# Two modulation pieces a unit in the dense stage, two weight folds in the next stage, and the last residual tile's store awaited there

## The edit

Unit u's iteration on SyncE's queue now requests piece 2u-1 at its head and piece 2u at its end, in place of piece u-1 at its end; no piece is left after the loop. Folds 2 and 3 move from the end of `dense` to the first chunk of `cell`. The last residual tile is added into `up`, stored from there, and the store is awaited in `cell` before its first reuse of the buffer.

```diff
@@ dense, sync
                 for u in range(1, UNITS):
+                    if 2 * u - 1 < UNITS:
+                        modulation(2 * u - 1)
                     if u > 1:
                         if u + 1 < UNITS:
                             unit(u + 1)
...
-                    if u > 1:
-                        modulation(u - 1)
+                    if 2 * u < UNITS:
+                        modulation(2 * u)
                     if u == UNITS - 2:
                         next_inputs()
                 sp.wait_ge(u_lo, 2 * UNITS)
                 for k in range(2):
                     sp.dma_start(m.bridge[k][:], next_wov[2 + k]).then_inc(m.ahead_w, 16)
-                modulation(LASTU)
                 store(UNITS - 2)
-                store(UNITS - 1)
-                for j in range(2):
-                    sp.wait_ge(h_out[j], 16 * UNITS // 2)
+                sp.wait_ge(added, 2 * LASTU + 2)
+                sp.dma_start(h0[LASTU], up).then_inc(m.h0_out, 16)
+                sp.wait_ge(h_out[0], 16 * UNITS // 2)
+                sp.wait_ge(h_out[1], 16 * (UNITS // 2 - 1))
+                sp.wait_ge(m.ahead_w, 16 * 8)
@@ dense, vector
                 def fold(k):
-                    v.wait_ge(m.ahead_w, 16 * (6 if k < 2 else 8))
-                    raw = m.row[2 + k] if k < 2 else m.bridge[k - 2][:]
-                    tt(raw, raw, gate[:], ALU.mult).then_inc(folded, 1)
+                    v.wait_ge(m.ahead_w, 16 * 6)
+                    tt(m.row[2 + k], m.row[2 + k], gate[:], ALU.mult).then_inc(folded, 1)
...
-                        tt(ht[t % 2][:, cols], ht[t % 2][:, cols], up[:, cols], ALU.add).then_inc(added, 1)
+                        to = up if t == LASTU else ht[t % 2]
+                        tt(to[:, cols], ht[t % 2][:, cols], up[:, cols], ALU.add).then_inc(added, 1)
...
                 y(UNITS - 1)
-                for k in range(2, 4):
-                    fold(k)
                 residual(UNITS - 2)
                 residual(UNITS - 1)
-                v.wait_ge(folded, 4)
+                v.wait_ge(folded, 2)
@@ cell, sync
                 z(0)
+                sp.wait_ge(m.h0_out, 16)
                 residual(0)
@@ cell, scalar
                 def out_weight(k):
-                    if k >= 4:
-                        act.wait_ge(wo_gated, k - 3)
+                    if k >= 2:
+                        act.wait_ge(wo_gated, k - 1)
@@ cell, vector
                 def fold(k):
-                    v.wait_ge(wo_in[k % 4], 16)
+                    if k >= 4:
+                        v.wait_ge(wo_in[k % 4], 16)
                     tt(wo_raw[k % 4], wo_raw[k % 4], gate[:], ALU.mult).then_inc(wo_gated, 1)
...
-                        if 2 <= k < 6:
+                        if k < 6:
                             fold(k + 2)
```

More of the change, by code:

```diff
@@ L3430, in trunk @@
             m.gb = own.enter_context(nc.sbuf_tensor("gate_run", [P, MH, MC], F32))
+            m.h0_out = nc.alloc_semaphore(name="h0_out")
             m.causal = own.enter_context(nc.sbuf_tensor("causal", [P, MC], F32))
```

## What the kernel has to compute

```python
def adaln(c, w, b):
    m = jax.nn.silu(c.astype(F32)) @ w.astype(F32) + b.astype(F32)
    shift, scale, gate = jnp.split(m[:, None, :], 3, axis=-1)
    return shift, scale, gate
...
for layer in range(DEPTH):
    shift, scale, gate = adaln(c, ada_w[layer], ada_b[layer])
    hn = rmsnorm(h, norm_g[layer]) * (1.0 + scale) + shift
    y = ...          # layer 0: concatenate([y_s5, y_m]) @ w_out
    h = h + gate * y
```

## The kernel as it stood

| | us |
|---|---|
| time, median of 3 (lowest, highest) | 2918.24 (2913.65, 2924.16) |
| span of the profiled execution | 2912.6 |
| TensorE busy in it | 2751.5 (94%) |
| VectorE busy | 1605.7 (55%) |
| ScalarE busy | 1116.9 (38%) |
| GpSimd busy | 641.9 (22%) |
| TensorE idle before the cell's first matmul | 17.25 |
| the same gap on the clock of the trace | 1571.6 to 1588.8 |

### Its profile

One profiled execution on the slowest core, in us unless ns is written; L12 is line 12 of the kernel. 1 busy time (PEld: TensorE's weight loads), 2 busy tenths in 40 slices (PEclk: granted clock), 3 DMA queues, 4 the chain that ended last, 5 costly groups with the idle time before them and its releaser, 6 DMA issues. The chain is left out here.

```text
span 2912.6 us, 37785 instructions
## 1 busy us (share of the span) xinstructions
PE 2751.5 (94%) x13535; PEld 2203.0 (76%) x13535; DVE 1605.7 (55%) x3263; ACT 1116.9 (38%) x2417; POOL 641.9 (22%) x528
## 2 busy tenths in 40 slices
PE   5899999999999899899997899998999999899999
PEld 2777887888888678678886688876787787677777
DVE  5485771655666466553443666675534541466664
ACT  3611221222222233344431566664423331366664
POOL 0005661544455200022333000000000000133332
PEclk7899999999999999999998899999999999999999
DMA  8226447445445455688986566864223443623332
GB/s 275 93 69 153 153 139 165 141 139 150 145 149 151 159 177 197 222 279 266 283 275 188 161 185 185 214 184 152 73 68 110 121 129 116 188 87 110 109 113 69
DMA packets 482766, 461.90 MB, mean 159 GB/s; under 512 B 150452, under 2 KB 375052, under 8 KB 481164
## 3 DMA queue, kind: packets, MB, share of 16 engines
q1 hardware_dynamic: 379076, 353.98, 41.6%
q10 hardware_dynamic: 103504, 105.51, 10.8%
HBM read 289.36 MB, written 171.09 MB: 158 GB/s over the span
## 5 line engine op out<-in xcount | busy, mean ns | idle before, releaser
L3036 PE MATMUL a_pg<-a_hT,a_whl 128*128 128x512 f32 x640 | 256.8, 401 | 3.4 <-DVE a_whl L903 3.4
L3038 PE MATMUL a_pg<-a_hT,a_whl 128*128 128x512 f32 x640 | 251.5, 393 | 0.0
L3037 PE MATMUL a_pg<-a_hT,a_whl 128*128 128x512 f32 x640 | 251.2, 392 | 0.0
L909 PE MATMUL p_g<-hT,w_hl 128*128 128x512 f32 x512 | 212.8, 416 | 3.6 <-PEq L576 3.6
L855 PE MATMUL pg<-hT,w_hl 128*128 128x512 f32 x512 | 206.2, 403 | 7.2 <-DVE w_hl L903 7.2
L856 PE MATMUL pg<-hT,w_hl 128*128 128x512 f32 x512 | 201.6, 394 | 0.0
L857 PE MATMUL pg<-hT,w_hl 128*128 128x512 f32 x512 | 201.6, 394 | 0.0
L911 PE MATMUL p_g<-hT,w_hl 128*128 128x512 f32 x512 | 201.0, 392 | 0.0
L910 PE MATMUL p_g<-hT,w_hl 128*128 128x512 f32 x512 | 200.5, 392 | 0.0
L3036 PEld LDWEIGHTS a_pg<-a_hT,a_whl 128*128 128x128 f32 x640 | 121.6, 190 | 42.0 <-issue 12.8
L3038 PEld LDWEIGHTS a_pg<-a_hT,a_whl 128*128 128x128 f32 x640 | 121.2, 189 | 26.3
(11 more groups left out here) (566 smaller groups left out, 6992.1 us busy)
## 6 DMA issues: line engine op xcount, KB each, us to landing
s_wt<-s5w_d SPq DMA_DIRECT2D x64, 354.0 KB
w_raw<-in_ev_w_in SPq DMA_DIRECT2D x32, 512.0 KB, 5.6
s5w_d<-gate_sums SPq DMA_DIRECT2D x32, 512.0 KB, 3.1
vo_d<-e_stage ACTq DMA_DIRECT2D x64, 256.0 KB, 3.8
ada_w<-in_ada_w SPq DMA_DIRECT2D x32, 384.0 KB, 7.0
shared<-h_d SPq DMA_DIRECT2D x24, 512.0 KB, 4.1
a_raw<-in_od_w_in SPq DMA_DIRECT2D x38, 256.0 KB, 3.4
gate_sums<-h_d SPq DMA_DIRECT2D x18, 512.0 KB, 3.9
```

The costliest lines, as they stand in the source:

```text
L909: nc.tensor.matmul(out, w(0, k), x(0, k), start=(k == 0), stop=False)
L3036: mm(bank, w[:, 0, k, :], x[:, 0, k, :], start=(k == 0), stop=False)
L3037: mm(bank, w[:, 0, k, :], x[:, 1, k, :], start=False, stop=False)
L3038: last = mm(bank, w[:, 1, k, :], x[:, 0, k, :], start=False, stop=(k == KC - 1))
```

## Expected

TensorE was taken to bound the dense stage, with SyncE's in-order queue, at two pieces a unit, making its loads late. Sum: 2918 + 49 (late loads) - 13 (shorter drain) = 2954 us; predicted 2953, between 2934 and 2972.

## Measured

The edit cost 2.1% of the run time.

The changed kernel took 2978.78 us (median of 4, 2976.95 to 2982.72); the kernel before, on the same chip, 2917.48 us (2913.65 to 2924.16). The ratio is 1.0212 (95% interval 1.0198 to 1.0225): 61 us slower. The forecast had been slower, at 2953 us and at most 2972.

The account below looks back on a forecast made before the run.

Parts of the forecast that it names:

- The gap before the cell: Drain after the dense stage's last product: falls from 17.2 to about 4 us, 13 us gained on the path.
- That the units would be late and none of it won back: Dense stage: TensorE starts unit 9 at 1457 instead of about 1408, about 49 us late, with nothing won back afterwards.
- The turn of the queue: SyncE's queue in the dense stage: two modulation pieces a unit take 27 us against TensorE's 21.8.
- The pieces themselves: Modulation pieces in the dense stage: about 12.5 us each, estimated 14.5 with unit loads beside; two a unit 27 us.
- the first piece: Start of the dense stage: piece 0, requested at 1236.22, takes about 21 us.
- from the loads to the unit's first product: Dense stage, unit 9: TensorE starts 10 us after the late load.
- What would have made it harmless: Dense stage: pieces under 11 us each, two fitting a unit, only the drain counts: 2905 us; faster by over 0.3%: 0.09.

## Afterwards

### Why the forecast had the direction right and the size too small

**The main cause.** A request for a modulation piece waits until GpSimd has used the piece before. The changed kernel requests two of them in each unit: an even-numbered one at the end of an iteration and an odd-numbered one at the head of the following iteration, right behind it. The queue of SyncE, which issues in program order, stands still there for a whole piece, with the next unit's loads behind it. In the changed kernel the queue waited 122.7 us for GpSimd between 1205 and 1480 and not at all in the kernel before. TensorE's idle time in the dense stage rose from 6.1 to 67.1 us, 57.4 of them ahead of a unit's first product, waiting for its x. With the modulation part alone the kernel took 2976.64 us (ratio 1.0206), with the rest of the change alone 2919.28 us (ratio 1.0007). With the same pieces requested back to back from GpSimd's own queue it took 2913.01 us (ratio 0.9987), with one piece a unit at the head of the iteration 2913.09 us (ratio 0.9981). The place has a part of its own: with the odd piece requested behind the next unit's loads, still two a unit, it took 2956.36 us (ratio 1.0136), 22 us less, though the queue waited just as long for GpSimd. The Trainium skill, in "DMA: Bandwidth & Descriptors", section "Anatomy of one DMA — SWDGE (gpsimd) path", says that the DMA engines never wait on semaphores and that any such wait is done by the issuing sequencer before dispatch. The trace agrees, with those 122.7 us, which stand in SyncE's queue between one request and the next.

**The gap before the cell: right.** The forecast had it fall from 17.2 to about 4 us, since no modulation piece is left behind the last product. It measured 3.86 us. The modulation part alone brought it to 6.1 us, the moved folds and the last store alone only to 16.0.

**That the units would be late and none of it won back: right.** TensorE's start of unit 9 had been put at 1408 before, as it was, and at 1457 after; it was 1479.49 after, and unit 15's last product came 71.4 us late, as late as unit 9.

**The turn of the queue: mis-sized.** This is the step that failed: from one unit's loads to the next the forecast counted two pieces and nothing else, 27 us, and it measured 29.8 in the mean (units 3 to 9: 26.0, 37.1, 26.1, 30.3, 32.7 and 26.4 us). The pieces themselves were nearly as forecast: from the request to the end of GpSimd's addition pieces 3 to 14 took 12.3 to 17.5 us, 13.7 in the mean, so 27.5 for two. The rest is time in which the buffer was free and the queue stood at another wait, 13.9 us in the six turns. The timeline has the quickest turn and the slowest:

```profile
1287.58 0.59 SPq L1627 DMA_DIRECT2D bridge<-xc_d  x1
...
1289.23 0.43 SPq L1642 DMA_DIRECT2D h_d<-e_h  x1
1298.65 0.33 SPq L1638 DMA_DIRECT2D e_h<-in_x  x1
1299.09 14.41 SPq L1651 DMA_DIRECT2D ada_w<-in_ada_w  x4
1313.55 0.60 SPq L1627 DMA_DIRECT2D bridge<-xc_d  x1
...
1317.14 0.33 SPq L1642 DMA_DIRECT2D h_d<-e_h  x1
1326.71 0.33 SPq L1638 DMA_DIRECT2D e_h<-in_x  x1
1327.09 0.66 SPq L1479 DMA_DIRECT2D mx_d<-t_ends  x1
1334.33 0.27 SPq L1482 DMA_DIRECT2D t_er<-mx_d  x1
1334.64 15.95 SPq L1651 DMA_DIRECT2D ada_w<-in_ada_w  x4
1350.63 0.59 SPq L1627 DMA_DIRECT2D bridge<-xc_d  x1
```

In the first turn the next residual input waits 9.4 us from the issue of the store whose buffer it takes (1289.23 to 1298.65). That wait runs beside the odd piece, which was used up at 1298.85, and costs nothing: the turn is the two pieces, as forecast. In the second the odd piece was used up at 1327.09, but the queue then waited for a small table of the gates to land before it is read back (1327.09 to 1334.33): 7.5 us with nothing under way for the pieces. The kernel before has the same two kinds of wait (78.6 and 7.2 us in all), but there they fell into time in which the queue was ahead. Against the forecast, the six turns brought 16.6 us, and the way to unit 3's loads 3.4, since the first piece took 24.3 us in place of about 21: unit 9's loads went out at 1466 and not at about 1447. With 13.4 us in place of 10 from the loads to the unit's first product, unit 9 was 71.4 us late and not 49. With the 4.4 us of the cell (below) this is the miss.

**What would have made it harmless: wrong.** The forecast's other side was pieces of under 11 us, so that two fit into TensorE's unit and the loss goes. With both GpSimd passes cut to half their columns, which leaves half of the modulation out, a piece took 11.1 us in the mean, at the edge of that condition, and the kernel still took 2957.05 us (ratio 1.0142). A turn of the queue took 27.9 us: the queue's other waits, about 9 us for a stored tile in each turn and in some of them a table of the gates, now outlast the odd piece, and the wait for the even piece comes on top.

**The clock: not in the sum, and no term of its own.** The 1539 products of the stage were busy 10.9 us longer than before. After TensorE's waits its products come 0.43 us apart, and then 0.23:

```profile
1299.99 0.80 PE L1898 MATMUL e_pg<-e_x,e_wh 128*128 128x512 f32 x1 [29.06 <-DVE e_x L1815]
...
1301.44 0.63 PE L1898 MATMUL e_pg<-e_x,e_wh 128*128 128x512 f32 x1
1301.86 0.63 PE L1899 MATMUL e_pg<-e_x,e_wh 128*128 128x512 f32 x1
...
1306.35 0.39 PE L1898 MATMUL e_pg<-e_x,e_wh 128*128 128x512 f32 x1
1306.57 0.39 PE L1899 MATMUL e_pg<-e_x,e_wh 128*128 128x512 f32 x1
```

The granted clock was 0.50 from 1300 to 1303, after TensorE had been idle for 29.06 us, and 1.00 from 1306 to 1309: the two levels, 1.2 and 2.4 GHz. Over the stage it was 0.92 against 1.00. The Trainium skill, in "TensorE: Matmul & The Clock Gate", section "What's actually happening", says that the array is at 1.2 GHz when idle and at 2.4 GHz when busy; the trace agrees. Since the next unit was waiting for its loads anyway, most of this probably only took the place of idle time: unit 9's start follows from its loads. That is argued and was not tested. In the two kernels that hardly waited the busy time was longer too, by 4.8 us with one piece a unit and by 5.0 with GpSimd's queue, and there it adds to the stage.

**The cell: 4.4 us not forecast.** It took 396.5 us against 392.1. One fold of 1.14 us lies on the path of the first chunk. The forecast put nothing for the moved folds there. With the moved folds and store alone the cell took 394.8 us, in the other kernels that have them 393.4 to 396.6; with the modulation part alone, where they stay in the dense stage, 392.8. So the moved parts bring 1 to 4 us; what sets the amount was not settled.

### What to carry to other kernels

Before a request is added to a queue that issues in program order, follow one turn of that queue with every wait in it, the new one and the landings and small tables that are hidden now, and compare it with the time of the engine that it feeds; that each single stream fits is not enough. A prefetch into a single buffer can't be made twice as dense from a queue that also feeds the critical engine: either the wait must be over by the time the request is reached (one piece a unit: 2913 us), or the requests go to the queue of the engine that frees the buffer (2913 us). A short tail is better bought by moving one request out of it than by doubling the rate from the start: here 13 us were won at the end for 72 us in the stage.

### What the runs showed of the hardware that was not expected

- The same 512 KB store lands much later when loads were issued just ahead of it. In the changed kernel it held its buffer for 9.4 us (1289.23 to 1298.65), behind a 768 KB piece and 1.5 MB of unit and tile loads, and for 4.0 us in the kernel before (issued at 1439.14, released at 1443.12), with only the tile's 512 KB load, 4.5 us earlier, just ahead of it. It is no matter of the change: in the kernel before, up to 1485, the five stores issued within 6 us of a unit's loads held their buffer for 9.6 to 15.9 us, the six issued 10 us or more after them for 3.8 to 5.1. In the changed kernel all seven up to 1480 were issued within 5 us and took 8.8 to 11.1. A queue that bunches its requests lengthens its own next wait.
- The whole queue can be read from its waits: the kernel before waits 48.8 us and 28.0 us for VectorE's results of the tiles, which says that it is ahead; 1.5 and 1.7 us in the changed kernel say that it is behind.
- A fold on VectorE that takes 1.2 us took 4.5 us in the kernel before, while GpSimd added a piece (the fold from 1569.04 for 4.50 us, GpSimd's addition from 1568.11 for 4.34 us). Its end falls into the gap that the change shortened, but it does not bind it: with the folds moved alone the gap was still 16.0 us.
